# Loading the first expert weights during the delta rule, and two gate matrices into idle arena space

**Profiler page.** One profiled execution on the slowest core, in us unless ns is written; L12 is line 12 of the kernel. 1 busy time (PEld: TensorE's weight loads), 2 busy tenths in 40 slices (PEclk: granted clock), 3 DMA queues, 4 the chain that ended last, 5 costly groups with the idle time before them and its releaser, 6 DMA issues.

```text
span 1079.8 us, 20471 instructions
## 1 busy us (share of the span) xinstructions
PE 898.5 (83%) x9320; PEld 677.1 (63%) x9320; DVE 338.7 (31%) x665; ACT 217.0 (20%) x382; POOL 105.1 (10%) x109
## 2 busy tenths in 40 slices
PE   4889998989999677767698999999999987766875
PEld 3479976878866444443446997677877744444542
DVE  0146465555142000000033647465613400000002
ACT  2324351212121000000040453321202200000000
POOL 0000021523001000000000002052500100000000
PEclk9889999999989988888998999999999888889888
DMA  9965386220387999999994356000409499999996
GB/s 381 425 261 213 139 344 256 81 78 9 128 344 308 421 421 422 421 422 420 418 432 188 118 234 244 5 2 7 158 1 404 173 422 421 421 420 422 421 421 254
DMA packets 33239, 299.05 MB, mean 277 GB/s; under 512 B 1792, under 2 KB 2048, under 8 KB 4992
## 3 DMA queue, kind: packets, MB, share of 16 engines
q1 hardware_dynamic: 32736, 296.67, 66.9%
q0 software_dynamic: 416, 1.05, 0.3%
HBM read 295.61 MB, written 2.10 MB: 276 GB/s over the span
## 4 chain that ended last, share of the span: by engine, by line
PE 55%; DMA 33%; DVE 7%; ACT 3%; issue 1%; POOL 0%; SPq 0%; DVEq 0%; POOLq 0%; ACTq 0%
DMA ring_all<-in_moe 31%; PE ps L879 8%; PE ps L814 5%; PE ps L558 4%; PE ps L560 4%; PE ps L559 4%; PE ps L668 4%; PE ps L480 3%; PE ps L534 3%; DMA ring<-in_ada_w 3%; PE ps L764 2%; PE ps L506 2%; PE ps L733 1%; PE ps L857 1%; PE ps L789 1%
## 5 line engine op out<-in xcount | busy, mean ns | idle before, releaser
L879 PE MATMUL ps<-ring_all,arena 128*32 128x256 f32 x2048 | 151.4, 462 | 98.6 <-DMA ring_all<-in_moe 97.4
L879 PEld LDWEIGHTS ps<-ring_all,arena 128*32 128x32 f32 x2048 | 82.1, 132 | 166.2 <-DMA ring_all<-in_moe 84.6
L558 PE MATMUL ps<-arena_r 128*128 128x256 f32 x384 | 109.9, 286 | 10.6 <-DVE ring_r L1306 10.6
L560 PE MATMUL ps<-arena_r,ring_r 128*128 128x256 f32 x384 | 110.3, 287 | 0.0
L559 PE MATMUL ps<-hT_r,arena_r 128*128 128x256 f32 x384 | 108.4, 282 | 0.0
L1641 DVE TENSOR_TENSOR arena<-ps,arena 128x256 f32<-128x256 f32 x16 | 6.8, 425 | 297.2 <-ACT arena L1216 297.2
L558 PEld LDWEIGHTS ps<-arena_r 128*128 128x128 f32 x384 | 74.0, 193 | 10.7 <-issue 10.7
L559 PEld LDWEIGHTS ps<-hT_r,arena_r 128*128 128x128 f32 x384 | 73.9, 193 | 0.0
L560 PEld LDWEIGHTS ps<-arena_r,ring_r 128*128 128x128 f32 x384 | 73.7, 192 | 0.0
L1306 DVE TENSOR_TENSOR ring_r<-ring,arena_r 128x2048 fp32r<-128x2048 f32 x24 | 54.8, 2291 | 56.5 <-ACT arena_r L1059 56.3
L480 PE MATMUL ps<-ring,condp 128*32 128x128 f32 x1536 | 55.1, 295 | 19.0 <-DMA ring<-in_ada_w 17.6
(11 more groups left out here) (276 smaller groups left out, 1102.5 us busy)
## 6 DMA issues: line engine op xcount, KB each, us to landing
ring_all<-in_moe SPq DMA_DIRECT2D x46, 4096.0 KB, 24.3
ring<-in_ada_w SPq DMA_DIRECT2D x16, 3072.0 KB, 11.0
ring<-in_w_feat SPq DMA_DIRECT2D x8, 3072.0 KB, 20.1
ring_all<-in_moe SPq DMA_DIRECT2D x4, 2048.0 KB, 22.3
ring<-in_w_tok SPq DMA_DIRECT2D x2, 2112.0 KB, 26.9
ring<-in_w_out SPq DMA_DIRECT2D x2, 2048.0 KB, 8.5
ring<-in_w_out SPq DMA_DIRECT2D x4, 1024.0 KB, 8.7
param<-in_param SPq DMA_DIRECT2D x2, 1280.0 KB, 17.2
```

Of the source, the lines that this page charges most:

```text
L558: mm(out, hi, ph_hi[:, k, :], start=k == 0, stop=False)
L560: last = mm(out, low[:, k, tile], ph_hi[:, k, :], start=False, stop=k == KT - 1)
L879: last = mm(ps[rows, 4, w * FF:(w + 1) * FF], xg[:, q % 2, k, rows], gate_rows(w, e, k), start=k == 0, stop=k == KT - 1, tile_position=(0, ...
```

**Timings so far.**

| what | before |
|---|---|
| time, median of 3 runs | 1082.71 us |
| time of the profiled execution | 1081.88 us |
| its span | 1079.8 us |
| PE busy | 898.5 us (83%) |
| DVE busy | 338.7 us (31%) |
| HBM read | 295.61 MB, 276 GB/s over the span |
| chain that ended last, by engine | PE 55%, DMA 33%, DVE 7%, ACT 3% |
| its largest line | DMA `ring_all<-in_moe`, 31% |

**Task.**

```python
def trunk_layer(x, cond, p, cache):
    ada = silu(cond) @ p['ada_w'] + p['ada_b']                # 1024 x 6144
    sh_m, sc_m, g_m, sh_f, sc_f, g_f = split(ada, 6)
    hm = rms_norm(x, p['norm_mix_w']) * (1 + sc_m) + sh_m
    m, st = token_mixer(hm, p, cache)     # one input projection; delta rule, retention, neighbourhood
                                          # attention, short convolution; concat @ w_out (1024 x 1024)
    x = x + g_m * m
    hf = rms_norm(x, p['norm_ffn_w']) * (1 + sc_f) + sh_f
    return x + g_f * hier_moe(hf, p), st

def hier_moe(x, p):                       # top-1 group of 4, top-2 of its 8 experts
    ...
    hg = einsum('nd,edf->nef', x, p['moe_w_gate'])            # 32 experts, each 1024 x 256
    hu = einsum('nd,edf->nef', x, p['moe_w_up'])              # 32 experts, each 1024 x 256
    act = silu(hg) * hu * combine[..., None]
    return einsum('nef,efd->nd', act, p['moe_w_down'])        # 32 experts, each 256 x 1024
```

**Change tried.** Per layer: the output weights no longer pass through the ring's slots in the list of loads, but go into the place of the down part (columns 16384 to 24576), with three semaphores of their own, after the layer's last adaLN piece has been consumed. The first group's gate and up parts are loaded ahead of them, each when the adaLN pieces in its place have been consumed; the down part is loaded after the whole output projection. Of the second group, two gate matrices (1 MB each, of four) go into the arena: one into the columns behind the experts' fields, after `gn_out`, and one into columns 0 to 2047, after the second norm's sum; that group's gate transfer carries the other two only, and its matmuls read each matrix from where it lies. The late part of the next layer's parameters is loaded after `gn_out` rather than after the routing. The last adaLN piece of the second layer's table goes to slot 3 instead of slot 1.

```diff
--- before.py
+++ after.py
@@ -80,16 +80,15 @@
     return s * per_group + 4 * (level - lowest) + 2 * g + 1 + transposed


-ADA, TOKW, FEAT, OUT = "ada_w", "w_tok", "w_feat", "w_out"
+ADA, TOKW, FEAT = "ada_w", "w_tok", "w_feat"

 LOADS = (
     ((ADA, 0, 0, 0), (ADA, 0, 1, 1), (ADA, 0, 2, 2), (TOKW, 0, 0, 3), (FEAT, 0, 0, 0), (FEAT, 0, 1, 1), (FEAT, 0, 2, 2), (FEAT, 0, 3, 3),
-     (ADA, 0, 3, 0), (ADA, 0, 4, 1), (ADA, 1, 0, 2), (ADA, 1, 1, 3), (ADA, 1, 2, 0), (ADA, 0, 5, 1), (ADA, 0, 6, 2), (ADA, 0, 7, 3),
-     (OUT, 0, 0, 1), (OUT, 0, 1, 2), (OUT, 0, 2, 3)),
+     (ADA, 0, 3, 0), (ADA, 0, 4, 1), (ADA, 1, 0, 2), (ADA, 1, 1, 3), (ADA, 1, 2, 0), (ADA, 0, 5, 1), (ADA, 0, 6, 2), (ADA, 0, 7, 3)),
     ((TOKW, 1, 0, 0), (FEAT, 1, 0, 1), (FEAT, 1, 1, 2), (FEAT, 1, 2, 3), (FEAT, 1, 3, 0), (ADA, 1, 3, 1), (ADA, 1, 4, 2), (ADA, 1, 5, 3),
-     (ADA, 1, 6, 0), (ADA, 1, 7, 1), (OUT, 1, 0, 1), (OUT, 1, 1, 2), (OUT, 1, 2, 3)),
+     (ADA, 1, 6, 0), (ADA, 1, 7, 3)),
 )

 ADA_ORDER = ((0, 0), (0, 1), (0, 2), (0, 3), (1, 0), (0, 4), (1, 1), (1, 2), (0, 5), (0, 6), (0, 7), (1, 3), (1, 4), (1, 5), (1, 6), (1, 7))
@@ -125,6 +124,8 @@

 TOKCOLS = 16 + 2 * HEADS * HD
 OUT_TILES = (4, 2, 2)
+OUT_AT = 2 * PIECE_W
+EARLY_GATES = 2
 assert QUAD * CAP == P and QUAD * SLOT == RING * SLOT


@@ -231,6 +232,8 @@

         sem = {name: ctx.enter_context(nc.semaphore(name)) for name in PER}
         slot_in = [ctx.enter_context(nc.semaphore(f"slot_in{j}")) for j in range(RING)]
+        out_in = [ctx.enter_context(nc.semaphore(f"out_in{i}")) for i in range(OUT_SLOTS)]
+        gate_in = [ctx.enter_context(nc.semaphore(f"gate_in{e}")) for e in range(EARLY_GATES)]
         const_rest = ctx.enter_context(nc.semaphore("const_rest"))
         const_in = ctx.enter_context(nc.semaphore("const_in"))
         cond_in = ctx.enter_context(nc.semaphore("cond_in"))
@@ -309,8 +312,13 @@
         gen_t = M("gen_t").rearrange("p (k t) -> p k t", k=2)
         piece = [ring_all[:, i * PIECE_W:(i + 1) * PIECE_W].rearrange("p (e r) -> p e r", e=QUAD) for i in range(PIECES)]

-        def gate_rows(w, e, k):
-
+        early_gate = [arena[:, at:at + KT * FF] for at in (MOE_W, 0)]
+        assert MOE_W + KT * FF <= ARENA_W
+
+        def gate_rows(q, w, e, k):
+
+            if q == 1 and w == 0 and e < EARLY_GATES:
+                return early_gate[e][:, k * FF:(k + 1) * FF]
             return piece[w][:, e, k * FF:(k + 1) * FF]

         def down_rows(kk, e, half):
@@ -378,9 +386,6 @@

                 if what == TOKW:
                     rows, width = src[what][w], KT * TOKCOLS
-                elif what == OUT:
-                    first, width = sum(OUT_TILES[:part]) * KT * P, OUT_TILES[part] * KT * P
-                    rows = src[what][w][:, first:first + width]
                 else:
                     rows, width = src[what][w, part], SLOT
                 sp.dma_start(ring[slot][:, 0:width], rows).then_inc(slot_in[slot], 16)
@@ -391,10 +396,8 @@
                     sp.wait_ge(sem["ada_mm"], ADA_TURN[w, part])
                 elif what == TOKW:
                     sp.wait_ge(sem["proj_mm"], rise(w, "proj_mm", 3))
-                elif what == FEAT:
+                else:
                     sp.wait_ge(sem["proj_mm"], rise(w, "proj_mm", 3 * part + 6))
-                else:
-                    sp.wait_ge(sem["out_mm"], rise(w, "out_mm", part + 1))

             def piece_in(i, four, landed):

@@ -427,22 +430,43 @@
                     if l == 0 and n == 5:
                         sp.dma_start(const[:, CONST_EARLY:CONST_W], src["const"][:, CONST_EARLY:CONST_W]).then_inc(const_rest, 16)
                         param_late(0)
-                for q in range(QUADS):
+                four = src["moe"][l, 0:QUAD]
+                consumed(*holds[0])
+                consumed(*holds[1])
+                piece_in(0, four, GATE)
+                consumed(*holds[2])
+                piece_in(1, four, UP)
+
+                consumed(*holds[3])
+                for i in range(OUT_SLOTS):
+                    part = slice(sum(OUT_TILES[:i]) * KT * P, sum(OUT_TILES[:i + 1]) * KT * P)
+                    sp.dma_start(ring_all[:, OUT_AT:OUT_AT + KT * D_MODEL][:, part], src["w_out"][l][:, part]).then_inc(out_in[i], 16)
+
+                for e in range(EARLY_GATES):
+                    if e == 0:
+                        sp.wait_ge(sem["gn_out"], rise(l, "gn_out", 1))
+                        if l + 1 < DEPTH:
+
+                            param_late(l + 1)
+                    else:
+                        sp.wait_ge(sem["out_mm"], rise(l, "out_mm", OUT_SLOTS))
+                        piece_in(2, four, DOWN)
+                        sp.wait_ge(sem["norm_mm"], rise(l, "norm_mm", 2))
+                    sp.dma_start(early_gate[e], src["moe"][l, QUAD + e][:, 0:KT * FF]).then_inc(gate_in[e], 16)
+                for q in range(1, QUADS):
                     if q == 1 and l + 1 < DEPTH:

                         sp.wait_ge(sem["route_dve"], rise(l, "route_dve", 1))
                         param_early(l + 1)
-                        param_late(l + 1)
                     four = src["moe"][l, q * QUAD:(q + 1) * QUAD]
                     for i, landed in enumerate((GATE, UP, DOWN)):
-                        if q == 0:
-                            for j in range(i * PIECE_W // SLOT, ((i + 1) * PIECE_W - 1) // SLOT + 1):
-                                consumed(*holds[j])
-                        else:
-                            sp.wait_ge(sem["piece_mm"], rise(l, "piece_mm", PIECES * (q - 1) + i + 1))
+                        sp.wait_ge(sem["piece_mm"], rise(l, "piece_mm", PIECES * (q - 1) + i + 1))
                         if q == QUADS - 1 and landed == DOWN:
                             down_half_in(0, four, DOWN)
                             down_half_in(1, four, DOWN_LAST)
+                        elif q == 1 and landed == GATE:
+                            sp.dma_start(piece[i][:, EARLY_GATES:QUAD, :], four[EARLY_GATES:QUAD, :, 0:KT * FF].rearrange("e p r -> p e r"))\
+                              .then_inc(slot_in[landed], 16)
                         else:
                             piece_in(i, four, landed)
             for i in range(NORM_PARTS):
@@ -806,7 +830,8 @@
                 pe.wait_ge(sem["sc_dve"], rise(l, "sc_dve", 1))
                 first = [sum(OUT_TILES[:i]) for i in range(OUT_SLOTS + 1)]
                 for i, tiles in enumerate(OUT_TILES):
-                    slot = weights_here(OUT, l, i)
+                    pe.wait_ge(out_in[i], 16 * l + 16)
+                    slot = ring_all[:, OUT_AT + first[i] * KT * P:OUT_AT + first[i + 1] * KT * P]
                     for m in range(tiles):
                         f = first[i] + m
                         for k in range(KT):
@@ -846,6 +871,9 @@
                 def piece_here(q, i):

                     pe.wait_ge(slot_in[i], piece_landed(l, q, i))
+                    if q == 1 and i == GATE:
+                        for e in range(EARLY_GATES):
+                            pe.wait_ge(gate_in[e], 16 * l + 16)

                 def gather(q):

@@ -876,7 +904,7 @@
                         for k in range(KT):
                             for e in range(QUAD):
                                 rows = slice(CAP * e, CAP * (e + 1))
-                                last = mm(ps[rows, 4, w * FF:(w + 1) * FF], xg[:, q % 2, k, rows], gate_rows(w, e, k),
+                                last = mm(ps[rows, 4, w * FF:(w + 1) * FF], xg[:, q % 2, k, rows], gate_rows(q, w, e, k),
                                           start=k == 0, stop=k == KT - 1, tile_position=(0, CAP * e), skip_group_check=True)
                         last.then_inc(sem["piece_mm"], 1)
```

**Predicted.** Where the change acts, the bytes of the expert weights were taken to bound the kernel. Two gate matrices less save 4.98 us a layer, 9.96 us in two, other moves nothing, giving 1072.8 us, range 1069 to 1078 us.

**Effect.** The edit saved 1.1% of the run time.

| | before | after |
|---|---|---|
| median | 1081.76 us (6 runs) | 1070.67 us (6 runs, 1069.42 to 1075.21) |
| ratio | 1 | 0.989, 95% interval 0.9864 to 0.9915 |
| time of the profiled execution | 1081.88 us | 1069.42 us |
| its span | 1079.8 us | 1067.4 us |
| share of the chain that is `ring_all<-in_moe` | 31% | 28% |

The account below looks back on a forecast made before the run.

Parts of the forecast that it names:

- The price of the bytes: Behind the first gate part, near 333 us: two gate matrices fewer, 2.10 MB at 421 GB/s, save 4.98 us a layer.
- Early gate and up buy nothing, because TensorE arrives late: First group's gate and up loaded early: no gain by itself, as TensorE arrives after output projection and routing without waiting.
- The queue does not run dry behind the half gate: At the second group's gate: the half gate lasts 5 us and the up part is issued about 3.6 us after it.
- the 30 us that the prediction gave them: Two early matrices and the down part fit into the 30 us in which 271 GB/s flowed before.
- The delta rule slowed by its new traffic: In both layers, 8.4 MB more per layer slows the chain 10%, 18 us, giving 1091 us; chance of slower 0.05.

**Why the prediction was right.**

**Main cause.** The change is faster because two gate matrices of 1 MB each leave, in each layer, the stretch in which the expert transfers run without a pause at 421 GB/s. With the early load of the first gate and up parts kept and the two matrices not in the arena, the kernel took 1082.85 us against 1082.06 us before (there the median of 21 executions; ratio 1.0005, 0.9992 to 1.0018); with the matrices in the arena and the early load undone it took 1070.3 us (ratio 0.9899, 0.987 to 0.9928), as with the whole change (1070.67 us, 0.989). TensorE's first wait of the stage, for the second group's up part, was 3.77 us before in the first layer, 4.02 with no early matrix, 1.49 with one and none with two. The headline part of the change, loading gate and up during the delta rule, is worth nothing by itself here.

- *The price of the bytes: right.* The prediction took 2.10 MB at 421 GB/s, 4.98 us a layer and 9.96 us in two. The experts' stages became 4.70 us (228.25 to 223.55) and 5.00 us (221.02 to 216.02) shorter, 9.7 us together. With one matrix in the arena they became 2.4 us each shorter, half of it.
- *Early gate and up buy nothing, because TensorE arrives late: right.* The first gate matmul began at 329.35 us before and at 328.84 after, and at 328.76 with gate and up issued only from 288 us on. In none of these does it wait for a transfer.
- *The queue does not run dry behind the half gate: right.* The half gate is issued at 332.55 us and the up part at 336.01, 3.5 us later, when the half gate still has 1.5 of its 5 us to go. The 18 us from 333 moved 395 GB/s, against 385 before. The down part and the second early matrix were in by 318 us (0 GB/s from 318 to 321), within the 30 us that the prediction gave them.
- *The delta rule slowed by its new traffic: not seen at the size feared.* The prediction's strongest way to end slower was that the new traffic slows this chain of small operations, by 10% or 18 us. From the adaLN matmuls ahead of it to the output projection it took 87.97 us before and 89.13 us after in the first layer (184.90 to 272.87, 184.79 to 273.92), and 89.42 and 89.51 us in the second (705.78 to 795.20, 699.78 to 789.29), while the mean traffic went from 51 to 147 and from 51 to 180 GB/s. The 1.2 us of the first layer appear also with gate and up late, so that the traffic of these two is not their cause.
- *What the sum left out.* The forecast was 1072.8 us from a before of 1082.7, so a gain of 9.9; measured were 11.1 by the medians and 12.4 between two spans. The rest is not in the transfers. In the profiled pair, 9.7 us come from the experts' stages, 0.5 us from what is ahead of the first and 2.2 us from what lies between them. The routing alone gave 3.1 us, more than these two together, and other pieces took a little back: its matmuls ran partly at half clock before and at full clock after. The chain's row of them, before and after, first layer:

```profile
311.18 4.57 PE ps L827 x32
```

```profile
312.24 3.75 PE ps L852 x32
```

From this row's start to that of the first gate matmul it was 18.17 us before and 16.60 after (329.35 - 311.18, 328.84 - 312.24); the second layer's 17.92 and 16.43 us (851.44 - 833.52, 844.04 - 827.61). That is 3.1 us in two layers. Whether the change causes this stays open. The prediction did not foresee it; that the gain came out 1.2 us above the forecast is in that sense luck. The fall showed in both layers in two traces of the kernel before and with one early matrix, in the second layer alone with none, and in no layer in the two traces with two early matrices; no part of the change was shown to account for it, and traffic alone does not (above 390 GB/s ahead of it the clock stayed up in one kernel and fell in another). The mean clock of all executions points the same way as the traces: 0.929 to 0.938 in 21 of the kernel before, 0.935 to 0.938 in ten with no early matrix, 0.935 to 0.945 in ten with one, 0.938 to 0.947 in twelve with two. So a faster clock goes with the early matrices, by a way that no run here shows. Executions of the changed kernel itself differ by 5.8 us, those at 1074.5 and 1075.2 us with a mean clock of 0.938 and those at 1069.4 to 1071.3 us with 0.944 to 0.947, so the 1 to 2 us beyond the bytes are also within what the time of one kernel moves from one execution to the next.

The Trainium skill (DMA: Bandwidth & Descriptors, section Bandwidth) gives a ceiling of 435 GB/s for the transfers of one core, and 425 GB/s measured for a large load with the neighbouring core idle. The traces agree: 420 to 421 GB/s over 183 to 196 us, before and after. The same section names about 358 GB/s for each core when both cores of an HBM domain stream, and further on says, without that condition, that it binds for loads from HBM; with one core at work the traces here do not bear the latter out. By 358 GB/s the two matrices would have been an estimated 5.9 us a layer, where 4.7 and 5.0 us were measured.

**What to carry to other kernels.**

Where a stage is bound by bytes, an early load is worth only the bytes that it takes out of the stretch in which the queue never rests: count from the moment at which the queue runs full, not from the first transfer of the stage. Loading earlier something that already lands in time moves traffic and nothing else; what paid here was idle space, two places of 1 MB, because only free space lets a load leave the saturated stretch. The length of a transfer in the chain (20 us here) is neither idle time (TensorE waited 3.8 us of it) nor the gain (5 us a layer): look at what the engine itself waits, and at when the later transfers end.

**What the runs showed of the hardware.**

- TensorE's granted clock fell from full speed to half, 2.4 to 1.2 GHz (0.50 in the slice from 316 us of the kernel before), after some 40 us (from 272.87 us on) in which the engine had been busy but for gaps of about 1 us or less, and it fell in one kernel and not in another with the same instructions and the same gaps: ahead of the routing both had the 1.02 us before the second sum of squares and the 0.53 us before the routing's matmuls. The Trainium skill (TensorE: Matmul & The Clock Gate, Part 1) says of the matmuls at the low clock when a kernel starts that their number varies from run to run of one kernel (6, 11 or 14); the changed kernel's executions, with mean clocks of 0.938 to 0.947, vary too, but no run here shows that it is for the same reason.
- In the first layer's delta rule the four kernels with the new home of the output weights show one pause of TensorE of 0.99 to 1.27 us, in a run of small matmuls, where no wait is recorded; the two traces of the kernel before do not have it, nor does the second layer. The row of the changed kernel's chain:

```profile
251.50 0.99 issue
```

It comes with the output weights' transfers (issued at 239 us) and without those of gate and up, so it goes with something other than the early load. Its cause was not tried.
